# Early splits of six gated blocks, and the last gating inside the output projection

### What does this kernel compute?

```python
def gla_block(x, c, s0, norm_g, ada_w, ada_b, w_in, w_g2, b_g, onorm_g, w_out):
    h, (gate,) = ada_mod(x, c, norm_g, ada_w, ada_b, 3)
    q, k, v, z, glow = jnp.split(h @ w_in, [KA, 2 * KA, 2 * KA + VA, 2 * KA + 2 * VA], axis=-1)
...
    o, s_fin = gla_recurrence(q, k, v, logg, s0.astype(f32))
    o = rms_norm(o, onorm_g).reshape(b_, t_, VA).astype(x.dtype)
    out = (o * jax.nn.silu(z)) @ w_out
    return x + gate * out, s_fin.astype(s0.dtype)
```

### Which lines change?

The loads of the first two weight tiles of the output projection and of the six kept blocks of G move into the last head, behind its last projections; the blocks land in the space of Hl (seen as U), the low part of the normalised input. ACT and DVE split them there, whole rows at a time, ahead of the sample tokens' output copy and of the sample state update, and split the two weight tiles in the last chunks. The gating of the last head moves into the projection's block. There TensorE first sums the six early blocks into both banks (j = 0 and 1) and then adds the last two blocks, which are gated and split meanwhile. Buffers are placed anew for this; the arithmetic is the same.

```diff
                 def head(i, last):
                     sp.dma_start(sst[:], A["state_gla"][:, bass.ds(i, 1), :, :].rearrange("b h k v -> k (b h) v")).then_inc(s_sin, 16)
+                    if last:
+                        for b in range(2):
+                            sp.wait_ge(s_lo, SPLITS + TILES * HA)
+                            sp.dma_start(K[f"w{b}"][:], A["w_out_a"].rearrange("(k p) n -> p k n", p=P)[:, :, b * P:(b + 1) * P]).then_inc(
+                                K["sem"](f"op_w_in{b}"), 16)
+                        sp.wait_ge(s_pout, 32 * (HA - 1) + 16)
+                        sp.wait_ge(s_proj, HA * UNITS + V_UNITS[(8, 9)] + 1)
+                        sp.dma_start(K["U"][:, 0:EARLY, :], SCR["G"].rearrange("(k p) t -> p k t", p=P)[:, 0:EARLY, :]).then_inc(s_gin, 16)
...
+                        if t == NT and last:
+                            act.wait_ge(s_gin, 16)
+                            for k in range(EARLY):
+                                A_(Hh[:, k, :], K["U"][:, k, :], ACT.Copy).then_inc(s_ohi, 1)
                         act.wait_ge(s_o, CH * i + t + 1)
...
+                        if t in (5, 6) and last:
+                            act.wait_ge(s_wop[t - 5], 16)
+                            A_(wh[:, t - 5], raw[t - 5][:], ACT.Copy).then_inc(s_ohi, 1)
...
+                        if t in (6, 7) and final:
+                            dve.wait_ge(s_ohi, t - 5)
+                            V.tensor_tensor(wl[:, t - 6], raw[t - 6][:], wh[:, t - 6], ALU.subtract).then_inc(s_olo, 1)
...
+                    if final:
+                        for k in range(EARLY):
+                            dve.wait_ge(s_ohi, 2 + k + 1)
+                            V.tensor_tensor(Hl[:, k, :], K["U"][:, k, :], Hh[:, k, :], ALU.subtract).then_inc(s_olo, 1)
                     dve.wait_ge(s_ups, i + 1)
...
-                    dve.wait_ge(s_ors, i + 2)
-                    for half in range(2):
+                    if not final:
+                        dve.wait_ge(s_ors, i + 2)
+                        for half in range(2):
...
-                    sp.dma_start(G[:, 0:LEFT, 0:THIRD], Gin[:, 0:LEFT, 0:THIRD]).then_inc(s_kept, 16)
-                    sp.dma_start(G[:, 0:LEFT, THIRD:T], Gin[:, 0:LEFT, THIRD:T]).then_inc(s_gin, 16)
...
+                def blocks(b, j, k0, k1, fresh):
+                    for k in range(k0, k1):
+                        if fresh and k >= EARLY:
+                            pe.wait_ge(s_lo, third_split(j, k))
+                        for n, (ws, gs) in enumerate(((wh, Gh), (wh, Gl), (wl, Gh))):
+                            mm = nc.tensor.matmul(ps[:, (3 * b + j) % 2, 0:THIRD], ws[:, b, k, :], thirds(gs[:, k, :])[j],
+                                                  start=(k == 0 and n == 0), stop=(k == KC - 1 and n == 2))
+                    return mm
...
+                        ahead = 2 if use == 0 and first and b == 0 else 0
+                        for j in range(ahead):
+                            pe.wait_ge(s_free, j + 1)
+                            blocks(b, j, 0, EARLY, False)
                         for j in range(3):
...
+                            if j >= ahead:
+                                pe.wait_ge(s_free, s * 6 + 3 * b + j + 1)
+                            blocks(b, j, EARLY if j < ahead else 0, KC, first and b == 0).then_inc(s_mm, 1)
...
                 def third(j, k):
-                    if Gin is not None and k == 0 and j < 2:
-                        act.wait_ge((s_kept, s_gin)[j], 16)
+                    if use == 0 and j == 0:
+                        act.wait_ge(s_g2, 2 * HA + k - EARLY + 1)
...
                 if use == 0:
                     dve.sem_inc(s_free, 2)
+                    dve.wait_ge(s_ors, HA + 1)
+                    for half in range(2):
+                        o = dst[:, half, :]
+                        V.scalar_tensor_tensor(o, o, K["vec"][:, V_ONORM + half:V_ONORM + half + 1], dst[:, 4, :], ALU.mult, ALU.mult).then_inc(s_g1, 1)
+                        dve.wait_ge(s_g1, 2 * (HA - 1) + half + 1)
+                        V.tensor_tensor(o, o, K["z"][:, half, :], ALU.mult).then_inc(s_g2, 1)
```

More of the change, by code:

```diff
@@ L110, in build @@
             setup(nc, A, SCR, K)
+            K["wh"], K["wl"] = sb("w_high", [P, 2, KC, P], c, F32R), sb("w_low", [P, 2, KC, P], c, F32R)
+            K["z"] = sb("z_gate", [P, 2, T], c)
             gla(nc, A, OUT, SCR, K)
+            K["ko"] = g.enter_context(nc.sbuf_tensor("ko", [P, NT + 1, P], F32, side="right"))
+            acc = rs = K["ko"][:].rearrange("p t k -> p (t k)")[:, 0:T]
+            sq = sb("no_sq", [P, 2, T], c)
+            ps = c.enter_context(nc.psum_tensor("no_ps", [P, 4, 512], F32))
+            norm = Norm(nc, K, K["B2"], rs, sq, acc, ps, [], 1)
+            out_proj(nc, A["w_out_a"], SCR["xT"], SCR["x1T"], K["B2"], M_A + 16, K, 0, norm,
+                     follow=((A["w_in_b"], "at_w_q_in"), (A["w_k"], "at_w_k_in")))
         K["B1"] = sb("B1", [P, KC, T])
@@ L114, in build @@
         K["G"] = sb("G", [P, KC, T])
[L115 to L122, removed]
         attention(nc, A, OUT, K, norm)
@@ L472, in gla @@
         part = lambda n, s: c.enter_context(nc.sbuf_tensor("gl_" + n, s, F32R))
-        raw, wh, wl = [K["w0"], K["w1"]], part("w_high", [P, 2, KC, P]), part("w_low", [P, 2, KC, P])
+        raw, wh, wl = [K["w0"], K["w1"]], K["wh"], K["wl"]
         wlow, lowh, lowl = K["wlow"], part("wlow_high", [P, KC, RANK]), part("wlow_low", [P, KC, RANK])
@@ L484, in gla @@
         cum = K["B2"][:, NL, :]
-        zs = tile("zs", [P, 2, T])
+        zs = K["z"]
         v = tile("v", [P, NT + 1, DV])
@@ L500, in gla @@
         X = K["B2"]
+        EARLY = 2 * (HA - 1)
         Gs, osq, ors = X[:, 0:2, :], X[:, 2:4, :], X[:, 4, :]
@@ L523, in gla @@
         s_wm = [sem(f"w_mod_in{b}") for b in range(MS)]
+        s_wop, s_gin, s_ohi, s_olo = [K["sem"](f"op_w_in{b}") for b in range(2)], K["sem"]("op_G_in"), K["sem"]("op_high_ready"), K["sem"]("op_low_ready")
         s_mrow, s_mfin = sem("mod_rows"), sem("mod_turned")
@@ L575, in _ @@
                 over_heads(sp, head)
[L576 to L579, removed]
                 sp.wait_ge(s_pout, 32 * HA)
@@ L1028, in head, with out_proj @@
                                                ALU.mult, ALU.add).then_inc(s_sst, 1)
-                    dve.wait_ge(s_ors, i + 2)
-                    for half in range(2):
[L1031 to L1035, removed]
+                    if not final:
+                        dve.wait_ge(s_ors, i + 2)
+                        for half in range(2):
+                            o = Gs[:, half, :]
+                            V.scalar_tensor_tensor(o, o, vec[:, V_ONORM + half:V_ONORM + half + 1], ors, ALU.mult, ALU.mult).then_inc(s_g1, 1)
+                            dve.wait_ge(s_g1, 2 * i + half + 1)
+                            dve.wait_ge(s_zs, 6 * i + 6)
+                            V.tensor_tensor(o, o, zs[:, half, :], ALU.mult).then_inc(s_g2, 1)
                     if final:
+                        dve.wait_ge(s_sst, SB * (i + 1))
                         dve.wait_ge(s_pout, 32 * (i + 1))
-                        dve.wait_ge(s_g2, 2 * (i + 1) + 2)
                 over_heads(dve, head)
-def out_proj(nc, W, resid, keep, dst, gate, K, use, norm=None, Gin=None, OUT=None, follow=()):
+def out_proj(nc, W, resid, keep, dst, gate, K, use, norm=None, OUT=None, follow=()):
     with ExitStack() as c:
         sem = lambda n: K["sem"]("op_" + n)
+        s_ors, s_g1, s_g2 = (K["sem"]("gl_" + n) for n in ("o_rstd", "o_normed", "o_gated"))
         ps = c.enter_context(nc.psum_tensor(f"op{use}_ps", [P, 2, 512], F32))
@@ L1056, in out_proj @@
         part = lambda n, s: c.enter_context(nc.sbuf_tensor(f"op{use}_{n}", s, F32R))
-        wh, wl = part("w_high", [P, 2, KC, P]), part("w_low", [P, 2, KC, P])
-        Gh, Gl = part("G_high", [P, KC, T]), part("G_low", [P, KC, T])
-        x = K[("B1", "B2")[use]][:, 0:2, :]
+        if use == 0:
+            wh, wl, Gh, Gl = K["wh"], K["wl"], K["Hh"], K["Hl"]
+            x = c.enter_context(nc.sbuf_tensor("op_x", [P, 2, T], F32))
+        else:
+            wh, wl = part("w_high", [P, 2, KC, P]), part("w_low", [P, 2, KC, P])
+            Gh, Gl = part("G_high", [P, KC, T]), part("G_low", [P, KC, T])
+            x = K["B2"][:, 0:2, :]
         sg = c.enter_context(nc.sbuf_tensor(f"op{use}_sg", [P, 2, TS], F32))
@@ L1063, in out_proj @@
         s_mm, s_free, s_sg, s_out, s_kept = sem("summed"), sem("added"), sem("sample_gated"), sem("tile_ready"), sem("kept")
[L1064 to L1067, removed]
+        mod, ident = K["mod"], K["ident"]
+        EARLY = (2 * (HA - 1), 0)[use]
+        source = lambda k: dst[:, k - EARLY, :] if use == 0 else K["G"][:, k, :]
+        s_hi, s_lo = sem("high_ready"), sem("low_ready")
         if OUT is not None:
@@ L1072, in out_proj @@
         GROUPS = [(r, min(r + 4, NT + 1)) for r in range(0, NT + 1, 4)]
```

(34 more changed lines are left out.)

### What does the profiler show before the change?

The page is one execution under the profiler, slowest core; times in us unless marked ns, Lnnn a source line. Parts: engine busy times, 40 slices in busy tenths (PEclk is TensorE's granted clock), DMA queues, the critical chain, the costliest instruction groups (busy, mean ns, idle before and its releaser), DMA issues. The chain is left out here.

```text
span 1802.1 us, 33186 instructions
## 1 busy us (share of the span) xinstructions
PE 1621.1 (90%) x10339; PEld 1343.8 (75%) x10339; DVE 805.3 (45%) x1589; ACT 751.2 (42%) x1537; POOL 233.2 (13%) x375
## 2 busy tenths in 40 slices
PE   5698999998998968969899998989989899898798
PEld 3488989988988958958586675867768576685598
DVE  4626527627527544362524335253352524425421
ACT  2534234225125223135545455454555546455411
POOL 1010100001001000002213021130311203030000
PEclk7699979988988978979999999999999999999899
DMA  9721232224123134423222131221312213132133
GB/s 305 244 71 48 72 115 76 59 75 129 48 73 118 36 95 146 148 75 95 64 68 82 39 92 55 71 85 41 99 36 79 74 49 97 35 91 57 52 116 96
DMA packets 129202, 158.00 MB, mean 88 GB/s; under 512 B 13442, under 2 KB 104097, under 8 KB 129130
## 3 DMA queue, kind: packets, MB, share of 16 engines
q0 software_dynamic: 23776, 73.46, 13.9%
q1 hardware_dynamic: 95450, 74.86, 13.5%
q10 hardware_dynamic: 9904, 8.65, 1.4%
HBM read 127.33 MB, written 29.59 MB: 87 GB/s over the span
## 5 line engine op out<-in xcount | busy, mean ns | idle before, releaser
L1448 PE MATMUL at_psP<-at_x_high,at_w_split 128*128 128x512 f32 x1024 | 255.9, 402 | 0.0
L1448 PEld LDWEIGHTS at_psP<-at_x_high,at_w_split 128*128 128x128 f32 x1024 | 191.0, 190 | 43.8
L1419 POOL DMA_DIRECT2D at_vc<-in_cache_v x256 | 138.4, 541 | 279.0 <-issue 279.0
L1151 PE MATMUL op_ps<-op_G_high,op_w_high 128*128 128x352 f32 x384 | 127.5, 332 | 27.0 <-DVE op_G_low L1221 23.0
L1813 DVE SCALAR_TENSOR_TENSOR at_w_split<-w,mod,at_w_split 128x128 fp32r<-128x128 f32 x256 | 70.1, 347 | 176.9 <-ACT at_w_split L1640 176.9
L621 PE MATMUL gl_psP<-Hh,gl_w_high 128*128 128x352 f32 x384 | 132.8, 346 | 1.7 <-ACT gl_low L807 1.4
L621 PE MATMUL gl_psP<-Hl,gl_w_high 128*128 128x352 f32 x384 | 129.1, 336 | 0.0
L621 PE MATMUL gl_psP<-Hh,gl_w_low 128*128 128x352 f32 x384 | 128.5, 335 | 0.0
L1448 PE MATMUL at_psP<-at_x_low,at_w_split 128*128 128x512 f32 x512 | 128.4, 392 | 0.0
L1151 PE MATMUL op_ps<-op_G_low,op_w_high 128*128 128x352 f32 x384 | 125.6, 327 | 0.0
L1151 PE MATMUL op_ps<-op_G_high,op_w_low 128*128 128x352 f32 x384 | 125.4, 327 | 0.0
(11 more groups left out here) (277 smaller groups left out, 3318.6 us busy)
## 6 DMA issues: line engine op xcount, KB each, us to landing
at_kc<-in_cache_k SPq DMA_DIRECT2D x256, 64.0 KB, 1.9
at_vc<-in_cache_v POOLq DMA_DIRECT2D x256, 64.0 KB, 2.2
w<-in_w_in_a POOLq DMA_DIRECT2D x24, 512.0 KB, 7.0
gl_wm<-in_ada_w_b POOLq DMA_DIRECT2D x24, 512.0 KB, 4.5
gl_wm<-in_ada_w_kv POOLq DMA_DIRECT2D x16, 512.0 KB, 6.4
w<-in_w_in_b POOLq DMA_DIRECT2D x16, 512.0 KB, 4.8
su_w<-in_ada_w_a POOLq DMA_DIRECT2D x6, 1024.0 KB, 10.4
su_w<-in_ada_w_a SPq DMA_DIRECT2D x6, 1024.0 KB, 15.1
```

What stands on the lines that cost most here:

```text
L1151: mm = nc.tensor.matmul(ps[:, u % 2, 0:THIRD], ws[:, b, k, :], thirds(gs[:, k, :])[j], start=(k == 0 and n == 0), stop=(k == KC - 1 and n ...
L1419: pool.dma_start(vc[:, bass.ds(n, 1), :], A["cache_v"][bass.ds(page, 1), :, bass.ds(i, 1), :].rearrange("n p h d -> p (n h) d")).then_inc( ...
L1448: mm = nc.tensor.matmul(psP[:, unit % 2, :], (wh, wl, wh)[n][name][:, k, :], halves((Xh, Xh, Xl)[n][:, k, :])[j], start=(r == 0), stop=(r ...
```

### How long did it take before?

| what | value |
|---|---|
| median of 3 runs | 1803.68 us (1802.59 to 1805.45) |
| profiled execution | 1804.91 us, span 1802.1 us |
| TensorE matmul busy, share of the span | 1621.1 us, 90% |
| DVE busy; ACT busy | 805.3 us, 45%; 751.2 us, 42% |
| window 640 to 656 us | PE busy 14.93 us, granted clock 0.68 |
| window 656 to 680 us | PE busy 7.58 us, granted clock 0.64, DMA share 0.54 |
| window 680 to 700 us | PE busy 17.15 us, granted clock 0.83 |
| window 700 to 720 us | PE busy 20.00 us in 128 matmuls, granted clock 1.00 |

### What was predicted before the run?

No engine was taken as full where the change acts: a serial tail, then a memory wait and splits, bound it. Saving 698.0 - 682.5 = 15.5 us gave 1803.7 - 15.5 = 1788.2 us, between 1783 and 1795.

### What happened to the run time?

Run time went down by 0.71%.

The changed kernel took 1795.54 us (median of 6 runs, 1790.65 to 1799.89) against 1804.76 us of the kernel before (median of 6 runs, 1802.59 to 1812.01). The ratio is 0.9929 with a 95% interval from 0.9905 to 0.9954, so the change makes the kernel faster by 0.7%, or about 12.8 us (0.0071 x 1804.76; the interval makes it 8.3 to 17.1 us). The profiled execution took 1799.89 us, with a span of 1797.0 us.

A forecast was written before the change was run, and what follows sets the result against it.

The forecast's parts named there:

- The gating hides under products of other blocks: Start of the projection's block: 5.2 us of gating hidden under 36 products, which take 5.6 us, or 11 us at half clock.
- The two banks ahead: Projection's tile 0: 36 products of two banks cover the gating; banks close at 676 to 679, third bank needs 3.8 us more.
- Saving of 15.5 us in the projection: Inverse norm to reading of tile 0: without memory wait and most splits, read at 682.5 instead of 698.0, saving 15.5 us.
- Nothing behind tile 0 gives it back: After output tile 0: TensorE is full, so later tiles start earlier by the same 15.5 us and nothing gives it back.
- ACT's slack and the moderate traffic speak against it: Last head: 3.2 MB load beside 0.5 MB modulation weights; over 20 us delay judged unlikely, one to three us loss possible.

### Why was the prediction nearly right?

Forecast: 1788.2 us, 15.5 us less than before, between 1783 and 1795. Measured: a ratio of 0.9929, which makes 1790.9 us of the 1803.68 us that the forecast started from; the median of the runs, 1795.54 us, lies 0.5 us above the range. The direction and the mechanism held. One step about the cost failed. The two errors pull opposite ways: 1.6 us more were saved in the projection than forecast, and 6.1 us were lost in the last head, where the sum had nothing. In the profiles that leaves 11.0 us of the 15.5. That the first error made up for a part of the second is luck.

The main cause of the gain is the early load and split of the six kept blocks. Before the change, from the inverse norm to the third sum of tile 0 it took 30.87 us, with the gating, the memory load and the splits in front of TensorE; after it, 13.75 us. With the load and splits alone put back to the start of the projection, that stretch was 29.09 us and the kernel as slow as before (ratio 0.9997, 0.9972 to 1.0021). A part of these 15.3 us is the form of that late load: one transfer, which landed in 11.0 us, where the kernel before had the first third of the columns after 5.4 us. Put together from the rows of the kernel before, a late load with its first third apart would make the stretch about 25.4 us. This estimate was not tried; by it the early load and splits carry 11.7 us of the 17.1 us saved there.

**The gating hides under products of other blocks: right.** The forecast put 5.2 us of gating under 36 products. TensorE was busy 13.29 of 13.35 us. With the gating put back in front of the block the stretch became 19.70 us, 5.95 us longer. With the load late and in one transfer the gating ended 5.7 us before the blocks were there, and the whole gain was gone. What moving the gating alone would save, with the load late and its first third apart as before, is open; the estimate of 25.4 us would make it about 5.5 us.

**The two banks ahead: right, and small.** Without them the stretch was 15.15 us in one profile, 1.4 us longer. 0.91 us of that is TensorE's wait for the splits of the late blocks.

**Saving of 15.5 us in the projection: a little too small.** Tile 0 was expected at 15.4 us after the inverse norm and came at 13.75 us, so the saving was 17.1 us. The forecast reckoned with up to 36 products at half clock. Ten were, from 679.46 to 682.5 (granted clock 0.50), and then the spacing fell from 0.29 to 0.16 us (granted clock 1.00).

**Nothing behind tile 0 gives it back: right.** From the third sum of tile 0 to the end the profile has 1104.1 us before and 1104.3 us after.

**"ACT's slack and the moderate traffic speak against it": this step failed.** It stood behind the claim that the load's collision with the modulation weights would cost nothing, or one to three us at most. ACT's slack was there: after the six copies it still waited 1.85 us for TensorE. And with the copies but without the traffic the last head took 39.06 us, with neither 39.12 us. The traffic was not moderate in the place that counts. The load of 3.2 MB filled the DMA engines (share 1.00 from 635.92 to 645.80), two modulation weight tiles took 8.8 and 9.3 us to land in place of 4.5 us, and TensorE, which takes one such tile in each of those chunks, waited 1.74 and 1.79 us. From the output copy of chunk 4 to the inverse norm the last head took 43.08 us in place of 36.97 us, so it lost 6.1 us. With the load cut to the sample columns and all copies and subtractions kept, it took 39.06 us: the collision costs 4.0 us. Some 2.3 us of these are the two waits, less the 1.21 us that TensorE waits for the last chunk's scores when the weights come in time (1.74 + 1.79 - 1.21). Another 1.5 us are clock: after the two pauses the first 16 products of the sample output ran in 3.47 us at a granted clock of 0.52, in place of 1.93 us at 1.00 before and 2.01 us at 0.94 without the traffic.

The Trainium skill, "DMA: Bandwidth & Descriptors", section "Issuing engines are not separate DMA queues", says that transfers started by different engines run on the same 16 DMA engines and interleave. The trace agrees: the load comes from SyncE's queue and the weights from GpSimd's, and the weights' landing rose from 4.5 us to 8.8 and 9.3 us while the load was under way.

**What stays open.** 2.1 us of the last head's loss remained without the traffic, and the same 2.1 us (39.12 against 36.97) with the kept blocks neither loaded nor split there. About 0.5 us of it is the early split of the weight tiles on DVE, as the traces read; no run puts that split back alone. TensorE waits 1.21 us for the last chunk's scores in both runs, and 0.69 us before. The rest is clock: the second half of the sample output took 3.58 and 3.57 us at a granted clock of 0.50, against 2.98 us at 0.62, and the sum of squares 6.34 and 6.68 us against 5.67 us. All five profiles of kernels with the change, whole or in part, show this, but of the kernel before there is one profile. Whether the change causes it was not tried.

### What carries over to other kernels?

When a stage begins with a load from memory and a conversion of data that was finished long ago, moving both into the stage before it is worth what the stage's first engine waits for: here the larger part of 17.1 us, 15.3 us as measured against a late load in one transfer and about 11.7 us by the estimate for one with its first third apart. Hiding the remaining serial work, the gating, under products was worth 5.95 us once that wait was gone; what it is worth alone was not measured. Price the moved transfer where it lands: ask which small transfers run there, how soon after its issue each is needed (here 6.4 to 7.0 us before the change, 641.76 - 635.38 and 638.25 - 631.24, against 4.5 us to land alone and 8.8 and 9.3 us beside the load), and whether TensorE's pauses will also cost its clock.

### What was not expected of the hardware?

The time before the GLA differs from run to run by as much as some of the effects studied. The GLA's first transfer was issued at these times, in the timelines of after, of the run without the traffic and of the late load:

```profile
84.59 0.35 SPq L563 DMA_DIRECT2D gl_masks<-in_masks  x1
```

```profile
78.18 0.35 SPq L563 DMA_DIRECT2D gl_masks<-in_masks  x1
```

```profile
86.90 0.35 SPq L563 DMA_DIRECT2D gl_masks<-in_masks  x1
```

Before the change it was 80.14. The instructions up to there are the same in the changed kernel and in all four experiments, and yet they spread over 8.7 us (86.90 - 78.18). The set-up is filled with loads: in the first 40 us the DMA share was 0.90 before and 0.89 after. Whether the loads cause the spread is not shown. Two spans of single profiles can therefore differ by several us without any change in the work before; stretches between two events inside the program do not suffer from it, and medians of many runs suffer less.

The clock's answer to pauses was uneven. After two pauses of 1.74 and 1.79 us the sample output began at half clock (3.47 us, granted clock 0.52). With the gating put back in the head the pauses were 1.75 and 1.77 us, and it began at 0.50 again. With the two banks ahead taken away there was one pause, of 3.22 us. It slowed the products of the chunk right after it (granted clock 0.67 from 637.1 to 642.3), and the first half of the sample output was then back at 1.93 us (1.00), in TensorE's timeline of that run:

```profile
637.11 0.64 PE L708 MATMUL gl_psP<-gl_wm,cT 128*32 128x128 f32 x16 [3.22 <-DMA gl_wm<-in_ada_w_b]
...
639.20 0.80 PE L691 MATMUL gl_psO<-gl_Am,gl_v 128*128 128x128 f32 x2
...
642.60 1.93 PE L765 MATMUL gl_psO<-gl_ec,gl_sst 128*128 128x4 f32 x16
```
